# Softmax row sums of an attention stage split by columns between VectorE and GpSimd

## What was changed

At every step VectorE adds (at the first step of a block, copies) columns 0 to 703 of Pb, and GpSimd columns 704 to 1023, each into its own columns of the same f32 accumulator. GpSimd's adds have a semaphore of their own, p_accg; ScalarE waits for both before it overwrites a buffer Pb, and `sums` waits for both before it reads accS. Nothing else is changed.

```diff
--- before.py
+++ after.py
@@ -197,6 +197,7 @@
     KT = mem.alloc(S, BF16, "B")
     VV = mem.alloc(S, BF16, "B")
     NP = 6
+    ND = 704
     Pb = [mem.alloc(1024, BF16, "B") for _ in range(NP)]
     accS = [mem.alloc(1024, F32, "B") for _ in range(2)]
     rinv = mem.alloc(1024, F32, "B")
@@ -287,7 +288,7 @@
     d_halo = sem("d_halo")
     k_mm, k_ev, w_mm, w_ev = [sem(n) for n in ("k_mm", "k_ev", "w_mm", "w_ev")]
     d_qx, d_kx = sem("d_qx"), sem("d_kx")
-    p_s, p_exp, p_pv, p_acc, p_sa, p_v1a, p_v1b, p_v2a = [sem("p_" + n) for n in ("s", "exp", "pv", "acc", "sa", "v1a", "v1b", "v2a")]
+    p_s, p_exp, p_pv, p_acc, p_accg, p_sa, p_v1a, p_v1b, p_v2a = [sem("p_" + n) for n in ("s", "exp", "pv", "acc", "accg", "sa", "v1a", "v1b", "v2a")]
     k_h1, w_h1 = sem("k_h1"), sem("w_h1")
     p_oc, p_sum, p_ln, p_inv, p_o = [sem("p_" + n) for n in ("oc", "sum", "ln", "inv", "o")]
     e_qa, e_qab, e_s, e_sc, e_p, e_sum, e_ssum, e_inv = [sem("e_" + n) for n in ("qa", "qab", "s", "sc", "p", "sum", "ssum", "inv")]
@@ -652,6 +653,7 @@
 
             h, qb = divmod(b, 2)
             e.wait_ge(p_acc, 64 * (b + 1))
+            e.wait_ge(p_accg, 64 * (b + 1))
             if qb == 1:
                 e.wait_ge(k_ev, min(16 * (h + 2), 16 * H))
                 e.wait_ge(w_ev, min(16 * (h + 2), 16 * H))
@@ -992,6 +994,7 @@
                 e.wait_ge(p_pv, n - NP + 1)
                 e.wait_ge(p_v2a, n - NP + 1)
                 e.wait_ge(p_acc, n - NP + 1)
+                e.wait_ge(p_accg, n - NP + 1)
             act(Pb[n % NP], psum[:, (n % 2) * 1024:(n % 2 + 1) * 1024], AF.Exp, scale=rstdk[:, kt * 8 + h:kt * 8 + h + 1]).then_inc(p_exp, 1)
             if b > 0 and kt == (13, 5)[qb]:
                 inverse(b - 1)
@@ -1297,10 +1300,10 @@
             if kt == 0:
                 if b > 1:
                     e.wait_ge(p_sum, b - 1)
-                e.tensor_copy(out=a, in_=Pb[n % NP]).then_inc(p_acc, 1)
+                e.tensor_copy(out=a[:, 0:ND], in_=Pb[n % NP][:, 0:ND]).then_inc(p_acc, 1)
             else:
                 e.wait_ge(p_acc, n)
-                tt(a, Pb[n % NP], a, ALU.add).then_inc(p_acc, 1)
+                tt(a[:, 0:ND], Pb[n % NP][:, 0:ND], a[:, 0:ND], ALU.add).then_inc(p_acc, 1)
             if kt == 1 and b > 0:
                 take_out(b - 1)
             if b > 0 and kt == (16, 8)[qb]:
@@ -1497,6 +1500,17 @@
         phase_end(e, 3)
         e.dma_start(out=wukT, in_=wukT_d, max_dma_last_dim=8192).then_inc(d_halo, 16)
         e.dma_start(out=ident, in_=ident_d).then_inc(d_halo, 16)
+        for n in range(64 * NBLK):
+            b, kt = divmod(n, 64)
+            a = accS[b % 2]
+            e.wait_ge(p_exp, n + 1)
+            if kt == 0:
+                if b > 1:
+                    e.wait_ge(p_sum, b - 1)
+                e.tensor_copy(out=a[:, ND:1024], in_=Pb[n % NP][:, ND:1024]).then_inc(p_accg, 1)
+            else:
+                e.wait_ge(p_accg, n)
+                tt(a[:, ND:1024], Pb[n % NP][:, ND:1024], a[:, ND:1024], ALU.add).then_inc(p_accg, 1)
         phase_end(e, 4)
 
         wload(wCb, wC_d[:, 0:2048], 8, d_wC)
```

## The program it belongs to

```python
SEQ = 8192; N_HEADS = 8; QK_NOPE = 128; QK_ROPE = 64; V_DIM = 128
def attend(q_blk):
    s = jnp.einsum('bqhd,bkhd->bhqk', q_blk, k).astype(jnp.float32) * scale
    p = jax.nn.softmax(s, axis=-1).astype(v.dtype)
    return jnp.einsum('bhqk,bkhd->bqhd', p, v)
```

## The kernel as it stood

| | |
|---|---|
| time, median of 3 runs | 3827.99 us (3827.32 to 3829.64) |
| profiled execution: its own time | 3832.79 us |
| profiled execution: span of the slowest core | 3831.0 us |
| spans of the 8 cores | 3794.8 to 3831.0 us |
| granted TensorE clock, mean by core | 0.878 to 0.888 |
| busy, whole span | PE 74%, DVE 61%, ACT 46%, POOL 12% |
| chain that ended last | PE 41%, DVE 29%, ACT 12% |

### Profiler output for the unedited kernel

How to read it: one execution, slowest core, us unless ns; L and a number is a source line. 1 busy time by engine, 2 the same in 40 slices (tenths; PEclk the granted TensorE clock), 3 DMA queues, 4 the chain that set the end, 5 groups by cost and what they waited for, 6 DMA issues and landing times.

```text
span 3831.0 us, 61983 instructions; the slowest of 8 cores (3794.8 to 3831.0 us)
## 1 busy us (share of the span) xinstructions
PE 2847.2 (74%) x20185; PEld 1316.3 (34%) x20185; DVE 2322.1 (61%) x2640; ACT 1777.2 (46%) x2000; POOL 465.9 (12%) x458
## 2 busy tenths in 40 slices
PE   3556454669888888888888888176669976779788
PEld 1212121243535353435343433032224432334333
DVE  4565644658888888888888888222311135652662
ACT  2343433438787777787778787111111112320330
POOL 3132221200000000000000000323332211000000
PEclk9677777879999999999999999576679987889989
DMA  5323121020000000000000000600043224444443
GB/s 132 89 63 94 50 88 36 0 51 2 22 3 22 3 21 4 21 4 21 4 20 5 20 6 1 156 1 1 1 55 34 23 88 50 50 71 91 54 64 74
DMA packets 148783, 152.78 MB, mean 40 GB/s; under 512 B 42368, under 2 KB 105984, under 8 KB 148480
## 3 DMA queue, kind: packets, MB, share of 16 engines
q0 software_dynamic: 88464, 55.36, 11.0%
q1 hardware_dynamic: 60016, 93.47, 8.4%
HBM read 176.88 MB, written 8.39 MB: 48 GB/s over the span
## 4 chain that ended last, share of the span: by engine, by line
PE 41%; DVE 29%; ACT 12%; issue 9%; DMA 5%; POOL 3%; DVEq 1%; ACTq 0%; POOLq 0%; SPq 0%
PE psum L310 28%; DVE big L1101 16%; ACT big L823 12%; DVE big L1092 7%; POOL big L1451 3%; PE psum L588 2%; DMA big<-xq 2%; DVE big L1166 2%; DVE big L1311 2%; PE psum L592 2%; PE psum L590 2%; PE psum L606 1%; PE psum L615 1%; DMA big<-xkv 1%; PE psum L633 1%
## 5 line engine op out<-in xcount | busy, mean ns | idle before, releaser
L310 PE MATMUL psum<-big 128*128 128x512 bf16 (+3 forms) x7015 | 1432.6, 362 | 663.4 <-ACT big L823 194.9
L823 ACT ACTIVATE big<-psum,big 128x1024 bf16<-128x1024 f32 (+3 forms) x1204 | 1286.5, 1084 | 575.6 <-PE psum L310 230.5
L1101 DVE TENSOR_TENSOR big<-big 128x1024 f32<-128x1024 bf16 (+4 forms) x1127 | 1340.3, 1191 | 254.1 <-ACT big L823 171.4
L310 PEld LDWEIGHTS psum<-big 128*128 128x128 bf16 x7015 | 611.7, 103 | 1474.7 <-issue 976.6
L823 ACT ACTIVATE big<-psum 128x512 bf16<-128x512 f32 (+5 forms) x489 | 300.6, 643 | 819.6 <-PE psum L310 749.2
L1092 DVE SCALAR_TENSOR_TENSOR big<-psum,big 128x1023 f32<-128x1023 f32 (+5 forms) x551 | 379.6, 721 | 286.3 <-ACT big L823 265.8
L1451 POOL TENSOR_TENSOR big<-big 128x512 bf16<-128x512 f32 (+5 forms) x326 | 368.3, 1152 | 1139.4 <-DVE big L1092 527.4
L588 PE MATMUL psum<-big 64*128 64x512 bf16 x1024 | 386.5, 377 | 55.5 <-ACT big L823 24.0
L1101 DVE TENSOR_TENSOR big<-psum,big 128x512 f32<-128x512 f32 (+3 forms) x192 | 109.9, 605 | 499.8 <-ACT big L823 224.9
L589 PE MATMUL psum<-big 64*128 64x512 bf16 x1024 | 391.9, 383 | 0.0
L591 PE MATMUL psum<-big 64*128 64x512 bf16 x1024 | 387.6, 379 | 0.0
(11 more groups left out here) (80 smaller groups left out, 2006.7 us busy)
## 6 DMA issues: line engine op xcount, KB each, us to landing
big<-xkv SPq DMA_DIRECT2D x16, 2048.0 KB, 15.1
big<-xq SPq DMA_DIRECT2D x12, 2048.0 KB, 10.6
big<-wup POOLq DMA_DIRECT2D x44, 512.0 KB, 6.2
big<-big SPq DMA_DIRECT2D x224, 64.0 KB, 2.0
big<-wdn POOLq DMA_DIRECT2D x16, 704.0 KB, 8.5
out<-big SPq DMA_DIRECT2D x32, 256.0 KB, 3.8
big<-posk SPq DMA_DIRECT2D x8, 512.0 KB, 4.1
big<-wC POOLq DMA_DIRECT2D x8, 512.0 KB, 24.7
```

The lines of the kernel that those rows point to most:

```text
L310: inst = e.matmul(out, lhsT=l, rhs=rh, start=(i == 0), stop=(i == len(pairs) - 1))
L823: return e.activation(out=out, in_=in_, func=func, **kw)
L1101: return e.tensor_tensor(out=out, in0=in0, in1=in1, op=op)
```

## On the chip

New time over old: 1.0057, so slower.

The changed kernel takes 3848.87 us (median of 4 runs, 3847.74 to 3853.04), the kernel before 3827.65 us beside it (3825.71 to 3829.64). The ratio is 1.0057, 95% interval 1.0040 to 1.0075: slower by 21 us. The prediction was 4000 us, range 3900 to 4130 us: the direction is right, the size is not. The whole times of the experiments are compared with the kernel before on the same chip: 3820 to 3858 us in 9 runs for the first four, 3823.94 us in one run for the last.

The account below looks back on a forecast made before the run. The prediction took the VectorE and GpSimd adds, taking turns, to set the attention step: 3828 us plus about 130 us in plain steps and 40 us in steps making the next head, so 4000 us, range 3900 to 4130 us.

Parts of the forecast that it names:

- The first step that failed: Attention steps: GpSimd's 320-column add takes 0.79 us after VectorE's 0.76 us, so a plain step goes from 1.33 to 1.55 us.
- The second step that failed: Steps making the next head: four go from 6.14 to some 6.5 us, 4 x 1.55 plus part of cast and waits; +40 us.
- the two terms: Attention stage: about +130 us from 576 plain steps and +40 us from 448 steps that make the next head.
- The other side: Attention adds overlap, ScalarE sets 1.13 us plain steps (-115 us), four making steps 5.4 us (-85 us); near 3630 us; faster: 0.10.

Follow-up runs that it names:

- the first four: Changed kernel with VectorE reading one operand: 3716.63 us; GpSimd only writing: 3714.34 us; 160 columns on GpSimd: ratio 0.9853; split in making steps only: ratio 0.9931.
- the last: Changed kernel with 512 columns each for VectorE and GpSimd in place of 704 and 320: 3969.79 us, against 3823.94 us for the kernel before.

## Looking back

### Why the forecast had the direction right and the size wrong

**The main cause.** The VectorE add and the GpSimd add of a step, which the change made out of one VectorE add, do not run side by side. Each reads two operands from SBUF, and each waits for the other to end. With VectorE's add replaced by a sum that reads only one operand, GpSimd's add of 320 columns took 0.805 us; with both adds in place it took 1.27 us. With GpSimd only writing, VectorE's add of 704 columns took 0.892 us; with both, 1.29 us in plain steps. These two runs leave out a part of the row sums and serve to separate the engines. Either took 3715 us, on a chip where the kernel before took 3820 to 3858 us. In the first of them 15 attention blocks took 1335.3 us, 107 us less than before and 122 us less than in the changed kernel. The conflict turns an expected gain of over 100 us against the kernel before into a loss of 21 us. That the second engine waits rather than shares was read before the change from one VectorE add of 1.38 us under a GpSimd add, against 0.67 us alone, and it held.

The Trainium skill states this rule, in "SBUF — State Buffer", section "Who interferes with whom": a VectorE instruction with two SBUF inputs contends with a GpSimd instruction that reads SBUF, not with one that only writes it. Both halves agree with the runs here: 1.29 us against a reading GpSimd, 0.892 us against a writing one. The Trainium skill also says there that the loser fully blocks for the whole instruction. In its ends the trace agrees (0.75 us of VectorE's 0.89 us come after GpSimd's end), but about 0.3 us of the two own durations do overlap, as below.

**The first step that failed: GpSimd's turn, 0.79 us.** The prediction took VectorE's turn as 0.76 us, from how long after GpSimd's end the add in the trace had ended. It measured 0.75 us. For GpSimd it took the whole duration, 1.26 x 320/512 = 0.79 us. That duration was right (0.805 us alone), but it is not a turn: 0.65 us passed between VectorE's end and GpSimd's, since the start of an add goes on under the other's. So the plain step was 1.40 us, not 1.55 us. The allowance was made for one engine and forgotten for the other. The two own durations add up to 0.892 + 0.805 = 1.70 us, and the step is 0.30 us less.

The other splits show that this overlap does not grow with the columns. GpSimd's add of 512 columns where VectorE did not hold it back (512 columns each), then that of 160 columns (864 and 160):

```profile
1416.43 1.16 POOL L1454 TENSOR_TENSOR big<-big 128x512 f32<-128x512 bf16 x1 [0.43 <-POOL big L1454]
```

```profile
1562.99 0.49 POOL L1454 TENSOR_TENSOR big<-big 128x160 f32<-128x160 bf16 x1
```

With 512 columns each the own durations are 0.69 us (VectorE) and 1.16 us (GpSimd), together 1.85 us, and the step was 1.57 us, 0.28 us less. With 864 and 160 they are 1.06 and 0.49 us, together 1.55 us, and the two turns 1.26 us, 0.29 us less.

**The second step that failed: making steps as four turns and a part of the cast, 6.14 to 6.5 us.** These are the 448 steps of which every fourth also makes keys and values of the next head, counted in groups of four. They went to 5.94 us, so the sign was wrong too. The prediction let the adds fill these steps, but VectorE stands idle for 1 us of the 5.94 us, and the time hangs on one add in four, the last before the cast. The timeline of the changed kernel over one group, from VectorE's cast to its next:

```profile
1557.25 0.68 DVE L1314 CAST big<-psum 128x512 bf16<-128x512 f32 x1
1558.08 0.37 PE L628 MATMUL psum<-big 64*128 64x512 bf16 x1 [0.45 <-DVE big L1314]
1559.69 2.19 ACT L825 ACTIVATE big<-psum,big 128x1024 bf16<-128x1024 f32 x2 [0.96 <-POOL big L1454]
1560.97 0.89 DVE L1104 TENSOR_TENSOR big<-big 128x704 f32<-128x704 bf16 x1 [0.79 <-ACT big L825]
1562.05 1.21 DVE L1104 TENSOR_TENSOR big<-big 128x704 f32<-128x704 bf16 x1 [0.19 <-ACT big L825]
1563.19 0.68 DVE L1314 CAST big<-psum 128x512 bf16<-128x512 f32 x1
```

TensorE's matmuls for the next head (L628) write the PSUM buffer that the cast reads. In the program they wait for the cast and stand ahead of the next scores; the scores release two exps; VectorE adds both and then comes to the next cast. The adds behind the cast are not in this loop. The cast's end to the first exp is 1.76 us, the two exps are 2.19 us, the end of the second exp to the end of its add is 1.39 us, and the cast is 0.68 us, started 0.08 us before the add's end: 5.94 us. The profile puts ScalarE's wait down to GpSimd, but the 1.76 us are the same in the runs in which GpSimd's add is not held up or is replaced.

The same loop of the kernel before:

```profile
1557.56 0.69 DVE L1311 CAST big<-psum 128x512 bf16<-128x512 f32 x1
1559.94 2.19 ACT L823 ACTIVATE big<-psum,big 128x1024 bf16<-128x1024 f32 x2 [1.34 <-PE psum L593]
1561.23 2.55 DVE L1101 TENSOR_TENSOR big<-big 128x1024 f32<-128x1024 bf16 x2 [0.53 <-ACT big L823]
1563.70 0.68 DVE L1311 CAST big<-psum 128x512 bf16<-128x512 f32 x1
```

Here the second add had to queue behind the first, of 1.23 us, and ended 1.65 us after its exp. In the changed kernel the first add of the pair starts just before GpSimd's and takes 0.89 us, so the second starts 0.25 us sooner; it is then held up by GpSimd and takes 1.21 us, about as long as before. That is the gain of 0.20 us a group. The time from the second exp's end to the end of its add is the only term that moves from run to run, and it gives the length of a group each time (medians of 104 or 105 groups):

| Columns and edit | exp's end to add's end, us | four making steps, us |
|---|---|---|
| 1024, kernel before | 1.65 | 6.14 |
| 704 and 320, changed kernel | 1.39 | 5.94 |
| the same, VectorE reads one operand | 1.06 | 5.60 |
| the same, GpSimd only writes | 1.06 | 5.61 |
| 864 and 160 | 1.41 | 5.96 |
| 512 and 512 | 1.72 | 6.27 |

The rest is 4.55 us in every split and 4.50 us in the kernel before, which is why 0.26 us less there gives 0.20 us. It also shows why 160 columns on GpSimd gain no more here: VectorE's first add of 864 columns (1.06 us) makes the second queue again, and GpSimd still holds that one up (1.16 us). Four turns and 0.3 us would give 5.3 us there. With the split in making steps alone, the 15 blocks took 23 us less than before, and the ratio was 0.9931 (0.9897 to 0.9964).

**The sum, with the two terms mended.** 576 plain steps at 1.40 - 1.33 = 0.07 us are +40 us, 112 groups of making steps at 5.94 - 6.14 = -0.20 us are -22 us: +18 us, against 19 us in the attention stage and 21 us in all. The forecast was +170 us. The plain steps account for 0.15 us x 576 = 86 us of the miss, the making steps for (6.5 - 5.94) x 112 = 63 us. In the plain steps the direction was right for the reason given; in the making steps it was wrong. The mended turn alone would have brought the making steps to 4 x 1.40 + 0.3 = 5.9 us, near the 5.94 us measured, but by luck: the same rule misses the other two splits by 0.6 us (5.3 against 5.96 us) and 0.3 us (6.6 against 6.27 us).

**The other side was overstated too.** Had the adds overlapped, the prediction gave 1.13 us to plain steps, 5.4 us to four making steps and 3630 us to the kernel. The two runs without the conflict took 3715 us: four making steps took 5.6 us, and four plain steps 5.08 us, 1.27 us each, with ScalarE idle 0.24 to 0.45 us between pairs of exps. VectorE's 1.33 us was thus only 0.06 us above the next limit in a plain step. This also shows in the run with 160 columns on GpSimd, whose plain steps sat at the same 5.08 us for four although its adds still took turns. Which of the waits between TensorE and ScalarE makes 1.27 us was not tried.

**What stays open.** That 0.3 us of the two adds overlap is measured from the ends; which part of an instruction it is was not separated. The profile calls its spans on GpSimd rough, so the length of a step is surer than how it divides into 0.75 and 0.65 us. No run moved the cast or the matmuls that wait for it, so the loop of the making steps is read from the program and the traces of seven kernels, and not from an edit of its own.

### What to carry to other kernels

Before giving part of a VectorE operation to an idle GpSimd, look in the trace for a pair of the same kinds of instruction that overlap: if one is stretched until the other ends, price the step as the sum of the two turns. Take each turn as the time from the other engine's end to its own, not as its duration alone, and do so for both engines. Look for a loop through several engines before adding up one engine's work: in the making steps only the last add before the cast counted. And keep GpSimd's share small: moving 160 columns in place of 320 turned a loss of 21 us into a gain of about 56 us.

### What the runs showed of the hardware

- The spans of two engines that wait for each other each contain the other's turn. VectorE 1287 ns and GpSimd 1266 ns in a step of 1.40 us look like two busy engines; alone the same instructions took 892 and 805 ns. Busy shares (VectorE 60%, GpSimd 46% of the span) overstate the work by as much.
- The overlap of two such adds was nearly the same in three splits: the step was 0.28 to 0.30 us shorter than the two own durations, with 864 and 160, 704 and 320, and 512 and 512 columns.
- A GpSimd fill of 768 f32 columns took 738 ns, and VectorE's adds beside it took 892 ns: writing alone does not collide. A VectorE sum along the row over 704 columns (one SBUF operand, 886 ns) left GpSimd's add at 805 ns. VectorE's copy of 1024 f32 columns from PSUM took 1211 ns (median) beside GpSimd's adds, 1219 ns without them.
- One SBUF operand is not always enough to stay clear. VectorE's copy from bf16 to f32 at the first step of a block took 527 ns for 704 columns where VectorE was first, but 826 ns for 512 columns in the split of 512 each, where it began at 1163.87 under GpSimd's copy and ended 0.28 us after that one's end.
- VectorE's multiplication of 1024 columns with two SBUF operands at the end of a block was stretched from 1219 to 1810 ns by GpSimd's adds, 0.59 us once a block.
